# Attention through the token rows: probabilities times tokens, then times the value weights, in an eight-core encoder layer

## The edit

The values are no longer projected for all tokens. For four of the 16 input tiles at a time, the token rows (scaled by their inverse root, split in two parts) are multiplied by the transposed probabilities of four heads, 4 x 66 = 264 columns; the mixed rows are scaled by the norm's gain, split, and multiplied by each head's value weights, 128 columns, with the 66 mixed rows stationary. The token rows are fetched twice more in row order (4 MB for the norm's squares at the start, 4 MB as chunks). Keys are first in the plan, values last. The heads' result is token-major and is transposed afterwards. The mean square is summed by ScalarE with an accumulator instead of squares, reductions and matmuls. The convolution's taps are spread anew.

```diff
+    plan = [k[0][0], k[0][1], value[0][0], gate[0][0], k[0][2], value[0][1], gate[0][1], k[0][3]]
+    plan += [value[0][2], gate[0][2], value[0][3], gate[0][3]]
+    plan += [k[1][0]] + q[0][0:2] + [k[1][1]] + q[0][2:] + [k[1][2]] + q[1] + [k[1][3]]
     for kg in range(4):
-        plan += [k[0][kg], value[0][kg], gate[0][kg]]
-    for kg in range(3):
-        plan += [v[0][kg], value[1][kg], gate[1][kg]]
-    plan += [value[1][3], gate[1][3], v[0][3]]
-    plan += [q[0][0], k[1][0]] + q[0][1:] + [k[1][1]] + q[1][0:2] + [k[1][2]] + q[1][2:] + [k[1][3]]
-    plan += v[1]
+        plan += [value[1][kg], gate[1][kg]]
+
+    assert len(plan) == C_MIX
+    for kg in range(4):
+        plan += [("rows", kg, kg, 0), v[0][kg], v[1][kg]]
...
+MIX_ORDER = [4, 5, 0, 1, 6, 7, 2, 3, 8, 9, 10, 11]
+LATER_ORDER = MIX_ORDER + [S_PROBS, S_PROBS_END, S_CONV, S_MIXED, S_KEYS]
...
-        CONV = {30: 2, 31: 3, 36: 4, 37: 3, 46: 3, 47: 3,
-                50: 4, 51: 2, 58: 1, 59: 3, 64: 2, 65: 1, 70: 1}
+        CONV = {30: 4, 31: 4, 36: 3, 37: 2, 46: 3,
+                66: 1, 68: 1, 70: 4, 71: 4, 76: 3, 77: 3}
...
+            def mixed_part(u, t):
+                kg, b = plan[u // 2][2], u % 2
+                dve.wait_ge(mixed_high_ready, 2 * KC * kg + KC * b + t + 1)
+                v.scalar_tensor_tensor(out=mixed_low[:, b, t, :], in0=acc[:, t, 0:HB * QROWS],
+                                       scalar=param(P_G1 + KC * kg + t), in1=mixed_high[:, b, t, :].bitcast(F32),
+                                       op0=ALU.mult, op1=ALU.subtract).then_inc(mixed_low_ready, 1)
...
-                        for blk in range(KEYS):
-                            vh, vl = v_tile(b, hh, blk)
-                            ph, pl = (t[:, hh, QROWS * blk:QROWS * (blk + 1)] for t in (probs_t_high, probs_t_low))
-                            mm(dst, vh, ph, start=blk == 0, stop=False)
-                            mm(dst, vh, pl, start=False, stop=False)
-                            last = mm(dst, vl, ph, start=False, stop=blk == KEYS - 1)
...
+                elif stage == "rows":
+
+                    b = u % 2
...
+                    for t in range(KC):
...
+                        for blk in range(KEYS):
+                            n, at = (u - b + blk // 2) % SPLITS, NCOL * (blk % 2) + P * t
+                            xh, xl = (w[:, n, at:at + P] for w in (w_high, w_low))
+                            ph, pl = (probs_t_high[:, b, blk, :], probs_t_low[:, b, blk, :])
+                            dst = acc[:, t, 0:HB * QROWS]
+                            mm(dst, xh, ph, start=blk == 0, stop=False)
+                            mm(dst, xh, pl, start=False, stop=False)
+                            done = mm(dst, xl, ph, start=False, stop=blk == KEYS - 1)
+                        if t < KC - 1:
+                            done.then_inc(mixed_made, 1)
+                elif stage == "v":
+                    for j in range(KC // 2):
+                        t = KC // 2 * (u % 2) + j
+                        pe.wait_ge(mixed_low_ready, 2 * KC * kg + KC * i + t + 1)
...
+                        for hh in range(HB):
+                            yh, yl = (y[:, i, t, QROWS * hh:QROWS * (hh + 1)] for y in (mixed_high, mixed_low))
+                            wh, wl = (w[:, u % SPLITS, NCOL * j + P * hh:NCOL * j + P * (hh + 1)] for w in (w_high, w_low))
+                            dst = side[0:QROWS, i, P * hh:P * (hh + 1)]
+
+                            mm(dst, yh, wh, start=first and j == 0 and hh == 0, stop=False, skip_group_check=True)
+                            mm(dst, yh, wl, start=False, stop=False, skip_group_check=True)
+                            done = mm(dst, yl, wh, start=False, stop=last and j == KC // 2 - 1 and hh == HB - 1,
+                                      skip_group_check=True)
```

More of the change, by code:

```diff
@@ L243, in hybrid_encoder_layer @@
[L243 to L246, removed]
+        h_high, o = place("h_high", [P, DT, S], F32R, o)
+        x_raw, _ = place("x_raw", [P, DT, S], F32, o)
+        h_low, e = place("h_low", [P, DT, S], F32R, o)
+        for n in range(8):
+            place_slot(S_TOKENS + n, (o - 4 * DT * S if n % 2 == 0 else o) + slot_bytes * (n // 2))
+        o = e
@@ new lines, in hybrid_encoder_layer @@
+        k_rows, o = place("k_rows", [P, KEYS, NCOL], F32, o)
+        stat_rows = [place(f"stat_rows{n}", [P, KEYS, NCOL], F32, r + slot_bytes * n)[0] for n in range(3)]
+        mixed_high, e = place("mixed_high", [P, 2, KC, HB * QROWS], F32R, r)
+        mixed_low, e = place("mixed_low", [P, 2, KC, HB * QROWS], F32R, e)
+        o = max(o, place_slot(S_KEYS, e))
+        h2_high, e = place("h2_high", [P, DT, QROWS], F32R, r)
+        h2_low, e = place("h2_low", [P, DT, QROWS], F32R, e)
+        place_slot(S_MIXED, e)
@@ new lines, in hybrid_encoder_layer @@
+        r = o
+        stat_rows.append(place("stat_rows3", [P, KEYS, NCOL], F32, r)[0])
+        probs_t_high, o = place("probs_t_high", [P, 2, KEYS, HB * QROWS], F32R, r)
+        probs_t_low, o = place("probs_t_low", [P, 2, KEYS, HB * QROWS], F32R, o)
+        e = place_slot(S_PROBS_END, place_slot(S_PROBS, r))
+        gate_act, e = place("gate_act", [P, KC * ROWS], F32, e)
+        gated, e = place("gated", [P, KC * ROWS], F32, e)
+        square_out, e = place("square_out", [P, NCOL], F32, e)
@@ new lines, in hybrid_encoder_layer @@
+        o = max(o, e)
+        r = o
+        q_rows, o = place("q_rows", [P, C], F32, r)
+        q_high, o = place("q_high", [P, HEADS, QROWS], F32R, o)
+        q_low, o = place("q_low", [P, HEADS, QROWS], F32R, o)
+        mix_high, e = place("mix_high", [P, DT, QROWS], F32R, r)
+        mix_low, e = place("mix_low", [P, DT, QROWS], F32R, e)
+        o = max(o, e)
+        hid, e = place("hidden_parts", [P, 2, KC, 2 * ROWS], F32R, r)
+        up_mid, e = place("up_middle_tap", [P, 2, KC * ROWS], F32, e)
@@ L279, in hybrid_encoder_layer @@
-        square_out, e = place("square_out", [P, NCOL], F32, e)
-        assert e <= ffn_second + slot_bytes
-        last = place_slot(S_CONV, o)
+        bias, o = place("bias", [P, S], F32, r)
+        attn_rows, _ = place("attn_rows", [P, C], F32, o)
+        probs, o = place("probs", [P, 2, S], F32, o)
+        gate_sig, o = place("gate_sigmoid", [P, NCOL], F32, o)
+        res, _ = place("residual_rows", [P, D], F32, r)
+        r = o
+        glu_rows, o = place("glu_rows", [P, NCOL], F32, r)
@@ L294, in hybrid_encoder_layer @@
[L294 to L302, removed]
+        tap_prod, o = place("tap_products", [P, 2, KC, QROWS], F32, o)
@@ L304, in hybrid_encoder_layer @@
+        prod_sum, o = place("tap_product_sum", [P, KC, QROWS], F32, o)
+        e = place_slot(S_CONV, r)
+        up_rows, e = place("up_rows", [P, 2, NCOL], F32, e)
+        down_rows, _ = place("down_rows", [P, 2, NCOL], F32, e - 4 * 2 * NCOL)
+        up_conv, e = place("up_conv", [P, 2, KC * ROWS], F32, e)
+        o = max(o, e)
         acc = ctx.enter_context(nc.psum_tensor("acc", [P, 4, S], F32))
@@ L306, in hybrid_encoder_layer, with score @@
         side = ctx.enter_context(nc.psum_tensor("side", [P, 2, S], F32))
-        score, attn_o = side[:, 0, :], side[:, 1, :]
+        def score(b):
+            return acc[:, KEYS - 1, :] if b else side[:, 0, :]
         ident = con[:, K_ID:K_ID + P]
@@ L315, in raw @@
             return raw_slots[slots[c][0]]
[L317 to L334, removed]
         def tiles(bank, width):
@@ L344, in hybrid_encoder_layer @@
         x_in = [sem(f"x_in{k}") for k in range(DT // 2)]
+        stat_in = [sem(f"stat_in{k}") for k in range(KEYS)]
         first_in, last_in, tables_ready, zeros_ready = (sem(n) for n in (
@@ L365, in hybrid_encoder_layer @@
             "block_done", "k_rows_ready", "k_squared", "k_scaled", "k_turned", "k_high_ready", "k_low_ready"))
-        v_high_ready, v_low_ready = sem("v_high_ready"), sem("v_low_ready")
+        mixed_made, mixed_high_ready, mixed_low_ready = (sem(n) for n in (
+            "mixed_made", "mixed_high_ready", "mixed_low_ready"))
         bias_ready, score_made, max_ready, exp_done, sum_inverted, probs_ready = (sem(n) for n in (
@@ L415, in hybrid_encoder_layer, with late_split, used_until, probs_t @@
         DOWN_END = [2 * (down_end(GROUPS - 2) + n + 1) for n in range(OUT_COLS - 1)]
+        def late_split(u):
+            return plan[u // 2][0] == "rows" and u % 2 == 1
+        def used_until(u):
+            return u | 1 if plan[u // 2][0] == "rows" else u
+        def probs_t(part, b, hh):
+            at = slice(QROWS * hh, QROWS * (hh + 1))
+            return (probs_t_high, probs_t_low)[part][:, b, :, at]
         def token_scale(blk):
@@ L428, in fetch @@
                 w = {"out": w_out, "down": w_down, "up_gate": w_up, "up_value": w_up}.get(stage, w_in)
+                src = x_tok[kg] if stage == "rows" else w[kg, n]
                 if before is not None:
                     sp.wait_ge(w_low_ready, 2 * before + 2)
```

(218 more changed lines are left out.)

272 lines of the change are left out of this document (100 added, 172 removed).

## The program it belongs to

```python
h = rmsnorm(x, norm1_g)                        # x (1, 512, 2048), all float32
u = h @ w_in                                   # value | gate | q | k | v, 1024 columns each
a = swish(layernorm(depthwise_conv31(value * sigmoid(gate))))
q, k = rmsnorm(q, q_norm_g) * 128 ** -0.5, rmsnorm(k, k_norm_g)      # 8 heads of 128
b = mixture of three dilated windows, softmax(q k^T - slope * distance) v
x = x + concat([a, b]) @ w_out
g, v = split(depthwise_conv3(rmsnorm(x, norm2_g) @ w_up))            # 5632 columns each
x = x + (silu(g) * v) @ w_down
```

## Where the time went without the edit

| | |
|---|---|
| time, median of 3 runs | 715.85 us (714.97 to 765.52) |
| profiled execution | 715.36 us, span of its slowest core 713.6 us |
| busy: PE, DVE, ACT | 675.2 (95%), 594.4 (83%), 554.6 (78%) us |
| DMA | 203.91 MB, mean 286 GB/s |
| chain that ended last | PE 44%, DMA 28%, DVE 17%, ACT 8% |
| 1 MB chunk, issue to landing | w_in 6.3 us, w_out 8.3 us, w_up 31.5 us |

### Its profile

One profiled execution on the slowest core, in us unless ns is written; L12 is line 12 of the kernel. 1 busy time (PEld: TensorE's weight loads), 2 busy tenths in 40 slices (PEclk: granted clock), 3 DMA queues, 4 the chain that ended last, 5 costly groups with the idle time before them and its releaser, 6 DMA issues.

```text
span 713.6 us, 8454 instructions; the slowest of 8 cores (706.5 to 713.6 us)
## 1 busy us (share of the span) xinstructions
PE 675.2 (95%) x3006; PEld 457.1 (64%) x3006; DVE 594.4 (83%) x844; ACT 554.6 (78%) x876; POOL 0.2 (0%) x4
## 2 busy tenths in 40 slices
PE   8899999999999999999989999999998889889886
PEld 4577877777778887655556666666664555445553
DVE  3669879988977655689989999999997888888995
ACT  4783577788767555679999999999987878779874
POOL 0000000000000000000000000000000000000000
PEclk9899999999999999999999999999999999999999
DMA  8988455564645699999999999999999999999991
GB/s 249 323 273 270 176 181 185 185 216 163 221 147 177 253 314 296 302 330 346 340 344 327 340 338 342 344 329 339 347 333 341 338 344 344 329 344 337 348 329 47
DMA packets 29383, 203.91 MB, mean 286 GB/s; under 512 B 3419, under 2 KB 3419, under 8 KB 5467
## 3 DMA queue, kind: packets, MB, share of 16 engines
q1 hardware_dynamic: 29341, 203.37, 85.0%
HBM read 202.83 MB, written 0.52 MB: 285 GB/s over the span
## 4 chain that ended last, share of the span: by engine, by line
PE 44%; DMA 28%; DVE 17%; ACT 8%; issue 3%; SPq 1%; ACTq 0%; DVEq 0%
DMA w_raw<-w_up_dram 19%; DVE w_low L773 13%; PE acc L1068 9%; PE acc L1070 9%; PE acc L1069 9%; DMA w_raw<-w_down_dram 5%; DMA x_raw<-x_t_dram 4%; PE side L1068 4%; ACT w_high L492 4%; PE side L1070 4%; PE side L1069 4%; PE acc L1284 2%; DVE up_conv L914 1%; ACT up_conv L492 1%; ACT up_middle_tap L492 1%
## 5 line engine op out<-in xcount | busy, mean ns | idle before, releaser
L773 DVE TENSOR_TENSOR w_low<-w_raw,w_high 128x1024 fp32r<-128x1024 f32 x376 | 443.1, 1221 | 80.4 <-ACT w_high L492 77.9
L492 ACT ACTIVATE w_high<-w_raw 128x1024 fp32r<-128x1024 f32 x376 | 384.6, 1061 | 94.2 <-PE acc L1070 40.9
L1068 PE MATMUL side<-w_high,h_high 128*66 128x512 f32 (+1 forms) x448 | 179.6, 401 | 12.8 <-DVE w_low L773 12.7
L1069 PE MATMUL side<-w_low,h_high 128*66 128x512 f32 (+1 forms) x448 | 177.3, 396 | 0.0
L1070 PE MATMUL side<-w_high,h_low 128*66 128x512 f32 (+1 forms) x448 | 177.1, 395 | 0.0
L1068 PEld LDWEIGHTS side<-w_high,h_high 128*66 128x66 f32 (+1 forms) x448 | 63.1, 141 | 63.2 <-DVE w_low L773 28.4
L1068 PE MATMUL acc<-w_high,h_high 128*128 128x512 f32 x256 | 101.7, 397 | 1.9 <-DVE w_low L773 1.9
L1070 PE MATMUL acc<-w_high,h_low 128*128 128x512 f32 x256 | 100.8, 394 | 0.0
L1069 PE MATMUL acc<-w_low,h_high 128*128 128x512 f32 x256 | 100.7, 393 | 0.0
L1070 PEld LDWEIGHTS side<-w_high,h_low 128*66 128x66 f32 (+1 forms) x448 | 63.2, 141 | 41.2 <-issue 0.4
L1284 PE MATMUL acc<-w_high,hidden_parts 128*128 128x512 f32 x176 | 74.4, 423 | 14.9 <-DVE w_low L773 14.5
(11 more groups left out here) (136 smaller groups left out, 479.5 us busy)
## 6 DMA issues: line engine op xcount, KB each, us to landing
w_raw<-w_up_dram SPq DMA_DIRECT2D x88, 1024.0 KB, 31.5
w_raw<-w_down_dram SPq DMA_DIRECT2D x43, 1024.0 KB, 32.5
w_raw<-w_in_dram SPq DMA_DIRECT2D x39, 1024.0 KB, 6.3
w_raw<-w_out_dram SPq DMA_DIRECT2D x16, 1024.0 KB, 8.3
x_raw<-x_t_dram SPq DMA_DIRECT2D x6, 512.0 KB, 17.4
x_first<-x_t_dram SPq DMA_DIRECT2D x2, 512.0 KB, 5.6
w_raw<-w_in_dram SPq DMA_DIRECT2D x2, 512.0 KB, 8.1
w_raw<-w_down_dram SPq DMA_DIRECT2D x2, 512.0 KB, 31.8
```

Source lines behind the costliest of these rows:

```text
L492: return nc.scalar.activation(*args, **kwargs)
L773: v.tensor_tensor(w_low[:, u % SPLITS, :], raw(u // 2)[:, HALF * half:HALF * (half + 1)], w_high[:, u % SPLITS, :].bitcast(F32), ALU.subtr ...
L1068: mm(bank, high(j), wh, start=first and j == 0, stop=False)
L1069: mm(bank, high(j), wl, start=False, stop=False)
```

## On the chip

Change in run time: +8.6%.

The changed kernel took 777.18 us (median; 775.59 to 778.02) against 715.59 us before: a ratio of 1.0862, 95% interval 1.0847 to 1.0877. One of the eight runs of the kernel before was a slow one (765.52 us); every ratio here compares fast runs alone. Slower was forecast, but the time lies 29 us above the top of the range.

A forecast was written before the change was run, and what follows sets the result against it. It took TensorE as the limit where the change acts and DMA as the bound of the later stretch. Its sum was 716 + 32 + 4 - 16 = 736 us, a little less for start packing: 733 us, range 702 to 748.

The forecast's parts named there:

- the price of the short matmuls: Mixed rows by value weights on TensorE: 384 matmuls of 128 columns at the slow 0.21 us, 82 us.
- its other terms: Besides TensorE's net: 4 us more for added token rows and mixing-stage waits, 16 us given back over eleven groups.
- The rival that the prediction named: Loading 128 stationary columns sets the 0.11 us; TensorE saves 22 us, 685 us; chance of faster by over 2%: 0.18.
- waits before the output projection: Four MB more token rows at the start and waits in the mixing stage add some 4 us.
- more prefetch: Token slots free before the mixing let weights run further ahead of the DMA-bound stretch: some 16 us less.
- the extra matmul work: TensorE before the output projection: 132 us added against 100 us removed, 32 us more.
- the stretch behind is paced by DMA: From 320 us the DMA is at 1.00 and 340 GB/s; about 34.5 us a group, 33 at best.

## Looking back

### Why the kernel became slower, and where the prediction was right and wrong

**The main cause.** The change made TensorE's work before the output projection some 30 us shorter and took away its cover. The kernel was slower by 61.6 us because TensorE then waited (53 us idle in the first 322 us, 7 us in the first 280 before) and ran part of that time at the lower clock, and because one waiting load kept the DMA queue from issuing anything for 47 us. Measured at the first addition of the output projection to the residual rows, 35.2 us were lost ahead of it (with 30 us less to do, so 65 us in all) and 27.4 us behind it. The 65 us are 46 us more of idle time and, by an estimate from the mean clock and the span, (1 - 0.963) x 776 - (1 - 0.988) x 714 = 20 us at the lower clock. Three edits show the causes. Moving the residual load from behind the ninth to behind the sixteenth weight chunk of the output projection took 22.0 us off 777.2; cutting the new statistics (the loads and squares of token rows for the norm) to a quarter took off 15.3; leaving out the keys' normalization took off 19.9. All three in one kernel gave 725.8 us, a ratio of 1.0105 in place of 1.0862. The last two leave computation out, so they show what these parts cost in this order, and are no mend.

**Why the cover went.** In the kernel before, the value projection over all tokens made units of 5.6 us on TensorE, and ScalarE and VectorE, which need 1.06 and 1.22 us to split a unit's weights, had the rest for side work. After the change most units between the key chunks are 1.4 us long and end before that work does. The control bears it out: leaving the keys' normalization out of the kernel before gave a ratio of 0.9987 (0.9969 to 1.0005), and out of the kernel after 19.9 us. The work is the same. Before, its first chain took 24 us and TensorE was busy for 24.7 of the 25 us around it; after, the chain took 17 us and TensorE was busy for 6.6 of them, because six units of 1.4 us (8 us) stood between the key rows and their transposes, where three of 5.6 us and six of 1.4 us (25 us) had stood. What stands beside the norm differs too (the statistics, the convolution's taps), and no run put long units back over it. That the length of the units is the reason is argued from the traces and not shown by a run of its own.

**The clock.** Where TensorE waited, the granted clock was partly at 1.2 GHz in place of 2.4: a mean of 0.80 from 60 to 100 us and 0.87 from 202 to 240 us, where it was 1.00 in both before. Over the span the slowest core had 0.963 against 0.988. By the Trainium skill ("TensorE: Matmul & The Clock Gate", the table in "Why this matters for your kernels"), idle gaps between bursts of matmuls bring the clock down. These windows agree: TensorE was busy for 24.4 of 40 us in the first of them and 28.5 of 38 in the second.

**The step that failed first: the price of the short matmuls.** The prediction read the products of 66 moving columns by 128 stationary ones, at 0.11 us, as a slow rate for short moving operands, and priced the 128-column matmuls at 0.21 us, 82 us in all. They took 0.060 us with their 66 stationary columns, 23 us in all; the 264-column ones took 0.121 us where 0.13 was assumed. So the change removes 30 us of TensorE's work where the prediction had 32 us added. The reading rested on transposes, whose spacing does follow the moving columns (0.11 us at 128, 0.06 us at 66). The float32r matmuls do not behave like them: 128 stationary by 66 moving take 0.11 us, 66 by 128 take 0.06 us. With the measured prices and its other terms the prediction's sum would have been 716 - 30 + 4 - 16 = 674 us, farther from 777 than 733 was: this wrong price hid part of what the next two steps missed. The rival that the prediction named, that 128 stationary columns set the 0.11 us, had this price right (0.07 us), and its time of 685 us wrong by 92 us. The Trainium skill says in "TensorE: Matmul & The Clock Gate", section "LDWEIGHTS (loading the stationary operand)", that loading a stationary operand takes its columns divided by 1.2, in ns; an estimate from that is 107 ns for 128 columns and 55 ns for 66. The two spacings of these matmuls agree with it; the transposes of the prediction, with 128 stationary columns at 0.06 us, do not, and no run here separates the load from the 128 moving columns in the 0.060 us.

**The step that was left out: waits before the output projection.** The prediction allowed 4 us for the extra rows at the start and waits in the mixing stage together. It came to some 65 us: 35.2 us later at the first residual addition, with 30 us less matmul work. TensorE's waits by the trace were 16.4 us for weight splits, 11.3 of them up to 80 us; 11.6 us for the keys' rows and their low part; 6.8 us for probabilities, 4.7 us for the heads' rows. Most lie ahead of the mixing stage. Three quarters of the statistics alone were worth 15.3 us, and the keys' normalization 19.9 us.

**The step with the wrong sign: more prefetch.** The prediction gave back 16 us because token slots come free before the mixing. They did, but the DMA then stood at 0.10 from 280 to 325 us, since the residual rows' load waits for the heads' last transposes and every later load stands behind it. The kernel before had issued all 16 chunks of the output projection and one more by 272 us; the kernel after had issued nine by 278 us and no more until 325 us. So when the output projection started, fetching was eight chunks less far ahead and not further; at 3.1 us a chunk (1 MB at 340 GB/s) that is an estimate of 25 us. From the first residual addition to the end it took 415.4 us in place of 388.0. With the load moved it took 392.8 us at the same first half. So this stretch lost 27 us where 16 were to be gained, and the queue's order explains 22 of them. No run shows where the other 5 us come from; with the load moved, fetching was still one chunk less far ahead than before the change.

**What was right.** Slower was right, but by luck: the extra matmul work that it rested on was not there. That the stretch behind is paced by DMA was right: with seven more chunks issued ahead of the residual load the kernel took 22 us less, and seven chunks at 340 GB/s are 22 us.

**What stays open.** The kernel with all three edits has 30 us less matmul work than the kernel before and is still 1% slower, although it also leaves computation out. The waits left in it, for probabilities, the heads' rows, the maximum and the gated rows, would be the place to look. Moving the scores and probabilities of the first four heads to longer units took off only 2.3 us, with the waits as long as before. No run separates the DMA and the ScalarE share of the statistics.

### What to carry to other kernels

Before shortening a bottleneck engine's units, list the side work that each unit covers, and compare the new unit's length with what the other engines must do in it; a control that leaves the side work out of the old kernel tells cover from cost. Reordering buffers for deeper prefetch is worth only what the issuing queue lets through: look for the one load in it that waits for late work. Price a matmul from a row of the same data type and kind, with stationary and moving sizes both like its own, and not from a transpose.

### What the runs showed of the hardware

A float32r matmul with 66 stationary and 128 moving columns went at 0.060 us, one with 128 stationary and 264 moving at 0.121 us, one with 128 stationary and 66 moving at 0.111 us. Transposes of float32 with 128 stationary and 66 moving columns went at 0.06 us, so their spacing does not follow the stationary columns. Among the float32r matmuls the larger stationary operand cost more than the larger moving one: the first kind has as many products as the third and took about half the time.
